# Hybrid decoder layer on one core: the WY inverse of the gated delta rule applied chunk by chunk inside the scan

## The edit

The slots that applied the inverse lose their matmuls and their evacuations. In the scan `m1` is now k S with the raw keys (`kbe` becomes a copy of the channel-major keys, the decay and beta go into column 9 of `col`), VectorE forms `rest = vb - e (k S)`, TensorE multiplies by the inverse (`applied`), VectorE copies the product to `vnew`, and the rest of the chunk is as before. A chunk so has one TensorE product and one VectorE operation more. The fill steps are dealt out anew: the two slots of the application go from 4 and 2 steps to 2 and 0, each chunk from 4 to 5 (one between `m1` and `applied`, one between `applied` and `m3`, three behind), the tail from 18 to 14; the sum stays.

```diff
@@ heads_block
+            rest = [u_val[:, 6 + j] for j in range(2)]
...
-                      kdec_m=1, uw=4, u_ev=2, w_ev=2,
+                      kdec_m=1, rest=NT, applied=NT,
...
-            per_slot = [10, 2, 3, 3, 44, 4] + LEVELS * [6] + [4, 2] + NT * [4] + [18, 4]
+            per_slot = [10, 2, 3, 3, 44, 4] + LEVELS * [6] + [2, 0] + NT * [5] + [14, 4]
@@ recur_pe
                 fill.slot(APPLY)
-                wt(pe, "kbe_m", i, 1)
-                for b in range(2):
-                    wt(pe, "uf", i, b + 1)
-                    for p in range(4):
-                        last = nc.tensor.matmul(banks[6 + b][:, p * P:(p + 1) * P], u_sb[b][:, p],
-                                                vb[:, 4 * b + p], start=True, stop=True)
-                    inc(last, "uw")
-                    for p in range(4):
-                        last = nc.tensor.matmul(banks[3 + b][:, p * P:(p + 1) * P], kbe[:, 4 * b + p],
-                                                u_sb[b][:, p], start=True, stop=True)
-                    inc(last, "uw")
                 fill.slot(APPLY + 1)
-                wt(pe, "qew", i, 1); wt(pe, "kdec_m", i, 1)
+                wt(pe, "kbe_m", i, 1); wt(pe, "qew", i, 1); wt(pe, "kdec_m", i, 1)
                 for c in range(NT):
-                    ws, ob, db = banks[5], banks[6 + c % 2], banks[3 + c % 2]
-                    if c < 2:
-                        wt(pe, "u_ev", i, c + 1); wt(pe, "w_ev", i, c + 1)
+                    ws, vn, ob, db = banks[5][:, :P], banks[5][:, P:2 * P], banks[6 + c % 2], banks[3 + c % 2]
+                    if c == 0:
+                        wt(pe, "uf", i, 2)
                     wt(pe, "sm", i, c + 1)
-                    inc(nc.tensor.matmul(ws[:, :P], w_t[:, c], state[c % 2][:], start=True, stop=True), "m1")
+                    inc(nc.tensor.matmul(ws, kbe[:, c], state[c % 2][:], start=True, stop=True), "m1")
                     if c >= 2:
                         wt(pe, "osq", i, c - 1)
                     nc.tensor.matmul(ob[:, :P], q_dec[:, c], state[c % 2][:], start=True, stop=False)
+                    fill.upto(done[SCAN + c] - 4)
+                    wt(pe, "rest", i, c + 1)
+                    inc(nc.tensor.matmul(vn, u_sb[c // 4][:, c % 4], rest[c % 2], start=True, stop=True), "applied")
                     fill.upto(done[SCAN + c] - 3)
                     wt(pe, "vn", i, c + 1)
                     inc(nc.tensor.matmul(db[:, :P], kdec[:, c], vnew[c % 2], start=True, stop=True), "m3")
@@ recur_act
-                for b in range(2):
-                    wt(act, "uw", i, 2 * b + 1)
-                    inc(nc.scalar.activation(u_val[:, 4 * b:4 * b + 4].rearrange("p a b -> p (a b)"),
-                                             banks[6 + b][:], ACT.Copy), "u_ev")
@@ recur_dve
-                for dst, c, name in ((kbe, 6, "kbe_m"), (kdec, 7, "kdec_m")):
-                    inc(nc.vector.tensor_tensor(dst[:], k_tok[:], col[:, c].unsqueeze(2).to_broadcast(F8),
-                                                ALU.mult), name)
+                nc.vector.tensor_scalar(col[:, 9], col[:, 6], -1.0, None, ALU.mult)
+                inc(nc.vector.tensor_copy(kbe[:], kc[:, :L].rearrange("p (a b) -> p a b", a=8)), "kbe_m")
+                inc(nc.vector.tensor_tensor(kdec[:], k_tok[:], col[:, 7].unsqueeze(2).to_broadcast(F8), ALU.mult), "kdec_m")
...
-                for b in range(2):
-                    wt(v, "uw", i, 2 * b + 2)
-                    inc(nc.vector.tensor_copy(
-                        w_t[:, 4 * b:4 * b + 4],
-                        banks[3 + b][:].rearrange("p (a b) -> p a b", a=4)), "w_ev")
                 fill.slot(APPLY + 1)
-                wt(v, "u_ev", i, 2)
                 for c in range(NT):
                     wt(v, "m1", i, c + 1)
-                    inc(nc.vector.tensor_tensor(vnew[c % 2], u_val[:, c], banks[5][:, :P], ALU.subtract), "vn")
+                    inc(nc.vector.scalar_tensor_tensor(rest[c % 2], banks[5][:, :P], col[:, 9, c:c + 1], vb[:, c],
+                                                       ALU.mult, ALU.add), "rest")
+                    wt(v, "applied", i, c + 1)
+                    inc(nc.vector.tensor_copy(vnew[c % 2], banks[5][:, P:2 * P]), "vn")
                     wt(v, "m3", i, c + 1)
```

## The program it belongs to

```python
kb = k * beta[..., None]
vb = v * beta[..., None]
A = jnp.where(strict, jnp.einsum('bhncd,bhnmd->bhncm', kb, k) * decay, 0.0)
T = lax.linalg.triangular_solve(A + eye, jnp.broadcast_to(eye, A.shape), left_side=True,
                                lower=True, unit_diagonal=True)
u = T @ vb
w = T @ (kb * jnp.exp(gc)[..., None])
attn = jnp.einsum('bhncd,bhnmd->bhncm', q, k) * decay
...
def step(S, xs):
    q_c, k_c, u_c, w_c, attn_c, gc_c = xs
    v_new = u_c - w_c @ S
    o_c = (q_c * jnp.exp(gc_c)[..., None]) @ S + attn_c @ v_new
    g_last = gc_c[..., -1]
    S = (S * jnp.exp(g_last)[..., None, None]
         + jnp.einsum('bhck,bhcv->bhkv', k_c * jnp.exp(g_last[..., None] - gc_c)[..., None], v_new))
    return S, o_c
```

## Where the time went without the edit

| what | value |
|---|---|
| time, median of 3 | 2257.81 us |
| the profiled execution's own time | 2251.64 us |
| its span in the profile | 2249.9 us |
| granted TensorE clock, mean | 0.981 of full speed |
| TensorE busy | 2154.2 us (96%) |
| VectorE busy | 1328.9 us (59%) |
| ScalarE busy | 778.5 us (35%) |
| `m1`, w S in the scan (L3141), x128 passes | 25.3 us busy |
| VectorE silu product of one tile (L2932) | 1.23 us |
| starts of `m3` in two neighbouring chunks of the last head | 1244.42 and 1246.21 us |
| idle time of TensorE at `m3` (L3147), matmuls and weight loads together | 8.4 us in 16 waits |

### Its profile

One profiled execution on the slowest core, in us unless ns is written; L12 is line 12 of the kernel. 1 busy time (PEld: TensorE's weight loads), 2 busy tenths in 40 slices (PEclk: granted clock), 3 DMA queues, 4 the chain that ended last, 5 costly groups with the idle time before them and its releaser, 6 DMA issues. The chain is left out here.

```text
span 2249.9 us, 35996 instructions
## 1 busy us (share of the span) xinstructions
PE 2154.2 (96%) x14198; PEld 2008.8 (89%) x14198; DVE 1328.9 (59%) x2414; ACT 778.5 (35%) x1743; POOL 202.6 (9%) x143
## 2 busy tenths in 40 slices
PE   8999999999999999999998799988999999989998
PEld 6898988799999999999998698768999999977775
DVE  4342314675766666675656434446766667656977
ACT  4332323234242423343333302444333233344343
POOL 0000000011010101010101000000000000007841
PEclk9999998999999999999999899999999999999999
DMA  6102024321221212130322245412322332267474
GB/s 200 47 28 88 17 74 120 76 65 56 60 64 51 81 44 80 35 96 21 94 76 74 93 160 203 143 58 66 87 77 85 89 89 84 70 233 260 153 257 157
DMA packets 233680, 219.98 MB, mean 98 GB/s; under 512 B 35683, under 2 KB 194704, under 8 KB 233522
## 3 DMA queue, kind: packets, MB, share of 16 engines
q1 hardware_dynamic: 191736, 171.98, 25.1%
q10 hardware_dynamic: 38878, 35.84, 4.6%
q0 software_dynamic: 2944, 10.49, 1.7%
HBM read 166.28 MB, written 54.54 MB: 98 GB/s over the span
## 5 line engine op out<-in xcount | busy, mean ns | idle before, releaser
L275 PE MATMUL bank<-xT_hi,w_lo 128*128 128x352 f32 (+1 forms) x1152 | 393.5, 342 | 0.0
L277 PE MATMUL bank<-xT_hi,w_hi 128*128 128x352 f32 (+1 forms) x1152 | 371.2, 322 | 0.0
L276 PE MATMUL bank<-xT_lo,w_hi 128*128 128x352 f32 (+1 forms) x1152 | 370.0, 321 | 0.0
L275 PEld LDWEIGHTS bank<-xT_hi,w_lo 128*128 128x128 f32 x1152 | 219.9, 191 | 1.5 <-issue 0.5
L276 PEld LDWEIGHTS bank<-xT_lo,w_hi 128*128 128x128 f32 x1152 | 221.0, 192 | 0.0
L277 PEld LDWEIGHTS bank<-xT_hi,w_hi 128*128 128x128 f32 x1152 | 218.8, 190 | 0.0
L1334 PE MATMUL bank<-xT_hi,f_lo 128*128 128x258 f32 x704 | 199.5, 283 | 0.2 <-DVE f_c L1461 0.2
L1338 PE MATMUL bank<-xT_hi,f_hi 128*128 128x258 f32 x704 | 198.6, 282 | 0.0
L1336 PE MATMUL bank<-xT_lo,f_hi 128*128 128x258 f32 x704 | 198.3, 282 | 0.0
L1334 PE MATMUL bank<-f_thi,f_lo 128*128 128x258 f32 x528 | 149.2, 283 | 1.0 <-DVE f_tlo L1310 1.0
L1338 PE MATMUL bank<-f_thi,f_hi 128*128 128x258 f32 x528 | 149.3, 283 | 0.0
(11 more groups left out here) (465 smaller groups left out, 5059.6 us busy)
## 6 DMA issues: line engine op xcount, KB each, us to landing
w_raw<-in_w_in SPq DMA_DIRECT2D x48, 512.0 KB, 3.9
f_raw<-in_w_ffn_in SPq DMA_DIRECT2D x44, 512.0 KB, 4.8
o_wr<-in_w_ffn_out SPq DMA_DIRECT2D x70, 256.0 KB, 4.6
o_sr<-act_scr SPq DMA_DIRECT2D x24, 704.0 KB, 4.2
act_scr<-f_y ACTq DMA_DIRECT2D x22, 512.0 KB, 3.2
gate_scr<-gate ACTq DMA_DIRECT2D x16, 516.0 KB, 3.0
mix_ta<-gate_scr SPq DMA_DIRECT2D x8, 516.0 KB, 4.9
mix_tb<-gate_scr SPq DMA_DIRECT2D x8, 516.0 KB, 5.8
```

What stands on the lines that cost most here:

```text
L275: nc.tensor.matmul(out, stat_lo, mov_hi, start=start, stop=False)
L276: nc.tensor.matmul(out, stat_hi, mov_lo, start=False, stop=False)
L277: return nc.tensor.matmul(out, stat_hi, mov_hi, start=False, stop=stop)
```

## Measured

Slower: a run takes 1.2% more time than it did.

The changed kernel takes 2279.43 us (median of four, 2276.8 to 2286.58) against 2255.28 us before: ratio 1.0119, 95% interval 1.0089 to 1.015, so it is slower, by 24 to 27 us. The span of the profiled execution grew from 2249.9 to 2279.6 us, 29.7 us.

A forecast was written before the change was run, and what follows sets the result against it. TensorE was taken to bound the kernel, its time being its work plus its waits. The terms -14 + 13 + 20 + 7 gave +26 us, cut to +22 us: 2280 us, range 2262 to 2294.

The forecast's parts named there:

- The removed work: TensorE, all heads: 8 of 16 inverse products per head go, 1.75 us per head, 14 us in all.
- The two legs of a chunk: Scan of seven heads: first leg waits about 0.05 us, second 0.18 us; about 1.8 us per head, 13 us.
- The bunches: VectorE's fill in seven heads: 1.2 us waiting before the first `rest`, 1.7 us in the third chunk's slot; 20 us.
- The last head: Last head's scan, without fill: a further round of 0.9 us in eight chunks costs 7 us.
- The 1.79 us: Last head's scan: the time a chunk takes before the change, to which a round of 0.9 us is added.
- the discount of 4 us: Taken off the sum, from +26 to +22 us, since part of the bunched work may slide into later gaps.

## Afterwards

### Why the prediction was right

**The outcome.** Slower by 1.2% was forecast as slower by 1.0%, and for the main reason that was given. The largest single cause is VectorE's fill work, the projection work for the next head that is woven into the recurrence of seven of the eight heads (the fed heads). The new slots and the removed block of matmuls bunch it ahead of two chunks of each fed head, and TensorE waits there for VectorE. Putting that work back into separate gaps, with TensorE's program left as changed, took the ratio to the kernel before from 1.0119 to 1.0043; in the trace each fed head lost 2.36 us, 16.5 us in seven. Keeping TensorE's clock up in the last head as well, by idle products, left 1.0029.

**The removed work, forecast at -14 us.** Right: one product costs 0.22 us from start to start, 128 passes are gone, and with VectorE's fill spread the fed heads were 0.24 us shorter than before, which is these 1.75 us less 1.5 us of waits between the inverse product and `m3`.

**The two legs of a chunk: 0.18 us of waiting was forecast from the inverse product to `m3`, and 0.05 from `m1` to the inverse product.** Right, about 1.5 us a head against 1.8. The first leg waits for nothing in a quiet chunk, one ahead of which VectorE has little fill (0.90 us, and 0.89 before). On the second, the weight load of `m3` stood idle for 0.19 to 0.21 us in each of the 56 chunks of the fed heads, 10.9 us in sum, where the kernel before had no such wait in a fed head. The matmul records hide it. The distance to `m3` shows 0.07 to 0.10 us of it in a quiet chunk, and a further 0.11 us stands behind `m3`: a product that had to wait is followed by the next after 0.33 us, not 0.22. The row of `m3`'s matmuls alone counts 3.1 us in 8 waits, all of the last head.

**The bunches, forecast at 1.2 and 1.7 us a head, 20 us in all.** Right in kind and a little large: the first chunk's leg from `m1` to the inverse product took 2.07 us where 0.93 is quiet, 1.14 us too long, and the fourth's 2.15, 1.22 too long; taking them out was worth 16.5 us. The second was mis-sized because operations overlap by about 0.09 us each on VectorE (three recorded as 3.20 us took 2.94) and the gap that they had to fit in was 1.7 us, not the 1.4 reckoned. With the new fill numbers put alone into the kernel before, the same bunch made one wait of 0.67 us a head, and none at the first chunk: the other wait needs the 3.49 us block of matmuls to be gone, which had hidden the two taps.

**The last head, forecast at 7 us for the added round.** The round is right; the clock was left out, and this is the step that failed. The head took 14.5 us more. Its scan, from the first `m1` to the output transposes, went from 20.7 to 36.0 us; with idle products that held the clock it was 28.0, so the round is at most 7.3 us and the clock about 7.9. The scan also began 2.9 us sooner behind the inverse, as 16 products were gone. The part ahead of it took 2.2 us more, also at a lower clock. Two runs speak against the change as the cause of these 2.2 us: with VectorE's fill put back TensorE has the same last head and did not show them, and the kernel before with the new fill numbers alone took 2.5 us more there.

The 1.79 us that the prediction took for a chunk of this scan is the shortest distance there, 2.06 is the mean; the sum does not depend on it.

TensorE came to the scan out of a wait of 2.38 us, and the granted clock fell from 1.00 to 0.50 about 1 us after its start, in both executions with the added round that were profiled without idle products. The three waits of a chunk then grew, and a chunk took 3.71 us against 3.00 with idle products, since a product's result at half clock reaches VectorE 0.31 us later (VectorE's wait behind a product is 0.58 us in the fed heads and 0.89 there). The Trainium skill, TensorE: Matmul & The Clock Gate, section "What's actually happening", names these two rates for the engine's clock, 1.2 and 2.4 GHz, and says that its own recent activity decides; the trace agrees, with 0.50 and 1.00 of 2.4 GHz, and with idle products in the scan it stayed at 1.00. The scan of the kernel before is not safe from this either: with the new fill numbers alone, which add no work to the last head, the clock fell 12 us into it, and the way from the inverse to the output transposes took 31.0 us in place of 28.1.

**The sum.** The seven fed heads were forecast at 3.0 us each and cost 2.12; the last head was forecast at about 5 us net of its removed products and cost 14.5. The two misses, -6 and +9 us, partly cancel, and the discount of 4 us for fill sliding into later gaps was about what the smaller bunches gave, though no fill slid. So the predicted 2280 us beside the measured 2279.4 owes something to luck. How long the clock is low in an execution moves the result too: the four of the changed kernel had mean clocks of 0.971, 0.971, 0.976 and 0.974 and took 2281, 2287, 2277 and 2278 us. The 14 executions with the added round and no idle products had means of 0.969 to 0.978, the 14 with idle products 0.979 to 0.985.

### What to carry to other kernels

When a filler deals work out by slots, changing the slots of one engine moves the work of all engines that follow it: count for each gap of the chain what the off-path engine will be given there, against the gap's length, before counting what the bounding engine saves. A serial chain that saves TensorE work by adding a round trip pays for it where no fill is left, here about 7 us in one head of eight. Such an unfed stretch is also where the clock can fall, and that can cost as much again.

### What the runs showed of the hardware

- A chain of round trips can lose the high clock. The changed kernel's scan went to 0.50 about 1 us after its start, behind a wait of 2.38 us, in both traces of it without idle products. The shorter chain of the kernel before kept 1.00 for 18.6 us in one execution and lost it after 12 us in another, with the same instructions of TensorE.
- At the half clock a 128 x 128 float32 product behind a wait was followed by the next after 0.59 us, in place of 0.33.
- Adding 56 useless products to the scan and 8 ahead of it shortened the stretch by 7.9 us in the trace; the medians fell by 3 to 7 us.
- A product behind one that had waited started 0.11 us later than in an unbroken row, and the matmul rows call none of it a wait. The row of the weight loads does: 0.20 us ahead of `m3` in each chunk of a fed head.
